# Loading the memory key cache at the memory split, the memory value cache after two value jobs, and one more tile in the spare slot

## What was changed

The spare slot gets a second tile, memv 0, after memk 0; the ring of four holds the other fourteen. memv 0 is loaded behind the eight out tiles and ahead of memk 5. The key cache is issued as soon as the memory is split, before GpSimd's first low part; the value cache is issued after the second memv job, behind the store of the states.

```diff
-RINGS_OF_SLOTS = ((range(FIRST_LATE), range(EARLY_SLOTS)), (MEM[1:], range(EARLY_SLOTS, EARLY_SLOTS + MEM_SLOTS)),
+RINGS_OF_SLOTS = ((range(FIRST_LATE), range(EARLY_SLOTS)), (MEM[1:KB] + MEM[KB + 1:], range(EARLY_SLOTS, EARLY_SLOTS + MEM_SLOTS)),
...
-                  (MEM[0:1], (SLOTS - 1,)))
+                  (MEM[0:KB + 1:KB], (SLOTS - 1,)))
...
-    late = [("memk", i) for i in range(5)] + [("out", j) for j in range(KB)] + [("memk", i) for i in range(5, KB)] + [("memv", i) for i in range(8)]
+    late = [("memk", i) for i in range(5)] + [("out", j) for j in range(KB)] + [("memv", 0)] + [("memk", i) for i in range(5, KB)]
+    late += [("memv", i) for i in range(1, 8)]
...
-        def cache_mem_load(eng):
+        def cache_mem_k_load(eng):
             eng.wait_ge(mem_low, KB)
             eng.dma_start(cmk[:, :, :], A["cache_mem_kT"].rearrange("k p t -> p k t")).then_inc(cm_landed, 16)
-            eng.wait_ge(job_done, JOBS_OF["memk"][0] + 1)
+
+        def cache_mem_v_load(eng):
+            eng.wait_ge(job_done, JOBS_OF["memv"][1] + 1)
             eng.dma_start(cmv[:, :, :], A["cache_mem_v"].rearrange("(m p) c -> p m c", p=P)).then_inc(cm_landed, 16)
...
-            split_low_pool(pool, {("memk", 5): (xres_load,), ("memk", 7): (cache_mem_load,)})
+            cache_mem_k_load(pool)
+            split_low_pool(pool, {("memk", 5): (xres_load,)})
             states_store(pool)
+            cache_mem_v_load(pool)
```

## What the kernel has to compute

```python
mem_n = rmsnorm(mem, p['g_mem'])
mem_k = heads(mem_n @ p['w_ck'], N_X_HEADS)      # prompt: computed here
mem_v = heads(mem_n @ p['w_cv'], N_X_HEADS)
...
def cross_attn(hn, mem_k, mem_v, w_cq, w_co):    # samples: with cache_mem_k, cache_mem_v
    q = heads(hn @ w_cq, N_X_HEADS)
    s = jnp.einsum('bthd,bmhd->bhtm', q, mem_k.astype(q.dtype)).astype(jnp.float32) * (X_HEAD_DIM ** -0.5)
    pr = jax.nn.softmax(s, axis=-1).astype(hn.dtype)
    o = jnp.einsum('bhtm,bmhd->bthd', pr, mem_v.astype(hn.dtype)).reshape(B, T, N_X_HEADS * X_HEAD_DIM)
    return o @ w_co
```

## Baseline

| what | measured |
| --- | --- |
| time, median of 3 runs | 580.2 us (580.06 to 581.82) |
| profiled execution: its own time | 583.02 us |
| its span (core 3, the slowest) | 581.2 us |
| spans of cores 0 to 7 | 572.8, 576.5, 572.1, 581.2, 577.4, 572.8, 569.5, 579.1 us |
| TensorE matmul busy, core 3 | 557.3 us (96%) |
| core 3: memory parts split (last low part ends) | at 307.2 us |
| core 3: loads of the late tiles begin | at 309.7 us |
| core 3: memk 5, low part made on GpSimd | 336.56 to 338.97 us |
| core 3: memk 5, job on TensorE begins | at 340.5 us |
| core 3: first and second memv job end on TensorE | 359.8 us |
| core 3: next memv job begins | at 367.55 us, after a wait of 7.8 us for a low part on VectorE |
| core 7, 320 to 400 us: longest TensorE wait | 9.6 us, line 1298, for the squares on ScalarE |
| cores 0, 1, 2, 4, 5, 6, 320 to 400 us: longest TensorE wait | 2.0, 3.4, 4.7, 7.8, 5.0, 4.6 us |

### Its profile

The page is one execution under the profiler, slowest core; times in us unless marked ns, Lnnn a source line. Parts: engine busy times, 40 slices in busy tenths (PEclk is TensorE's granted clock), DMA queues, the critical chain, the costliest instruction groups (busy, mean ns, idle before and its releaser), DMA issues.

```text
span 581.2 us, 9933 instructions; the slowest of 8 cores (569.5 to 581.2 us)
## 1 busy us (share of the span) xinstructions
PE 557.3 (96%) x4250; PEld 524.3 (90%) x4250; DVE 210.4 (36%) x385; ACT 194.4 (33%) x324; POOL 66.0 (11%) x113
## 2 busy tenths in 40 slices
PE   7999999999999999999999987799999999999995
PEld 6999999997878799586999987799799999999995
DVE  3959830103373734661363370214401222221001
ACT  5974221213362624241653231424322400001002
POOL 0041200001000022200002480030003000000111
PEclk9899999999999999999999999699999999999999
DMA  8632430204514229913005969198219998887701
GB/s 226 221 109 73 131 116 1 73 1 127 186 68 146 73 72 292 346 41 100 10 1 139 344 193 241 56 300 284 73 43 326 341 354 283 287 267 239 261 3 39
DMA packets 27451, 94.24 MB, mean 162 GB/s; under 512 B 4104, under 2 KB 4392, under 8 KB 27408
## 3 DMA queue, kind: packets, MB, share of 16 engines
q1 hardware_dynamic: 22640, 76.00, 40.1%
q0 software_dynamic: 4768, 17.61, 9.7%
HBM read 87.73 MB, written 5.86 MB: 161 GB/s over the span
## 4 chain that ended last, share of the span: by engine, by line
PE 83%; DMA 5%; DVE 4%; issue 4%; ACT 3%; POOL 0%; SPq 0%; DVEq 0%; POOLq 0%; ACTq 0%
PE psum L394 27%; PE psum L406 19%; PE psum L347 14%; DMA w_raw<-in_weights 4%; PE psum L1242 3%; PE psum L698 3%; PE psum L378 2%; PE psum L740 2%; PE psum L725 1%; DMA x_raw<-in_xT 1%; PE psum L852 1%; PE psum L812 1%; PE psum L1477 1%; PE psum L1410 1%; PE psum L1022 1%
## 5 line engine op out<-in xcount | busy, mean ns | idle before, releaser
L406 PE MATMUL psum<-w_hi,x_parts 128*128 128x256 f32 x576 | 105.4, 285 | 1.9 <-DVE ml_k_T L554 1.2
L347 PE MATMUL psum<-x_parts,w_hi 128*128 128x344 f32 x432 | 102.9, 331 | 2.9 <-DVE x_parts L478 2.6
L394 PE MATMUL psum<-gained,w_raw 128*128 128x136 f32 x832 | 97.3, 279 | 0.0
L394 PEld LDWEIGHTS psum<-gained,w_raw 128*128 128x128 f32 x832 | 96.7, 190 | 0.4 <-issue 0.4
L406 PEld LDWEIGHTS psum<-w_hi,x_parts 128*128 128x128 f32 x576 | 89.1, 191 | 3.5 <-DVE ml_k_T L554 1.4
L406 PE MATMUL psum<-w_lo,x_parts 128*128 128x256 f32 x288 | 81.2, 282 | 0.0
L347 PEld LDWEIGHTS psum<-x_parts,w_hi 128*128 128x128 f32 x432 | 75.3, 194 | 5.0 <-DVE x_parts L478 2.1
L309 DVE TENSOR_TENSOR w_lo<-w_raw,w_hi 128x1024 fp32r<-128x1024 f32 x37 | 46.6, 1261 | 88.5 <-ACT w_hi L298 88.3
L298 ACT ACTIVATE w_hi<-w_raw 128x1024 fp32r<-128x1024 f32 x44 | 45.9, 1054 | 88.0 <-DMA w_raw<-in_weights 88.0
L347 PE MATMUL psum<-x_parts,w_lo 128*128 128x344 f32 x192 | 61.8, 322 | 0.0
L406 PEld LDWEIGHTS psum<-w_lo,x_parts 128*128 128x128 f32 x288 | 54.9, 191 | 0.0
(11 more groups left out here) (300 smaller groups left out, 773.7 us busy)
## 6 DMA issues: line engine op xcount, KB each, us to landing
w_raw<-in_weights SPq DMA_DIRECT2D x129, 512.0 KB, 5.2
x_raw<-in_xT SPq DMA_DIRECT2D x8, 516.0 KB, 10.5
bias<-in_prompt_bias POOLq DMA_DIRECT2D x8, 512.0 KB, 4.4
w_raw<-in_weights SPq DMA_DIRECT2D x8, 384.0 KB, 4.5
out_kT_s<-k_T POOLq DMA_DIRECT2D x1, 2064.0 KB, 10.5
k_T<-in_win_kT POOLq DMA_DIRECT2D x1, 2048.0 KB, 16.0
v_rows<-in_win_v POOLq DMA_DIRECT2D x1, 2048.0 KB, 15.0
out_v_s<-v_rows POOLq DMA_DIRECT2D x1, 2048.0 KB, 11.4
```

Of the source, the lines that this page charges most:

```text
L347: mm = nc.tensor.matmul(PS[:, b, 0:CW], view(t, w, KB, P)[:, k], xhl[:, k, part, c], start=(k == 0 and w == 0 and part == 0), stop=(k == K ...
L394: mm = nc.tensor.matmul(PS[:, b, 0:NO], w_raw[s][:, i * P:(i + 1) * P], x(k), start=(k == 0), stop=(k == last))
L406: mm = nc.tensor.matmul(PS[:, b, 0:2 * P], lhs(k, part, jb["part"]), view(t, w, 4, 2 * P)[:, i], start=(k == 0 and w == 0 and part == 0), ...
```

## Expected

TensorE was taken to bound the kernel, starving in the slowest core's memory stage. From 580.2 us, 10.8 (7.8 wait, 3.0 slow running) came off and 2.6 (1.6 wait, 1 lower clock) was added: 572.0 us, range 567.5 to 577.0.

## Measured

New time over old: 0.9889, so faster.

| what | before | after |
| --- | --- | --- |
| median | 580.72 us (580.06 to 581.82, 4 runs) | 574.25 us (573.21 to 575.36, 4 runs) |
| ratio, 95% interval | | 0.9889 [0.9864, 0.9914] |
| profiled execution, own time | 583.02 us | 575.36 us |
| its span (core 3) | 581.2 us | 573.6 us |
| memory stage, core 3 | 65.7 us | 55.4 us |

The change made the kernel 6.5 us faster. "Memory stage" stands here for the time from the first matmul of line 1022 (1023 after; 310.3 us on core 3 before) to the first matmul of the out jobs (376.0 us). It cuts each core's span in three: what goes before (305.3 to 311.4 us in these two profiles), the stage, and the rest, 205.1 to 205.2 us on all eight cores before.

What follows compares the result with a forecast made beforehand.

Steps and rivals of the forecast that it cites:

- The 7.8 us wait: Slowest core, between second and third memv jobs: TensorE's 7.8 us idle for tiles should go once both caches move away.
- 3.0 us more: Behind that wait TensorE ran slowly, 48 matmuls in 8.64 us; 3.0 us should come back, making 10.8 on core 3.
- The other cores were to lose their waits: Core 7, next slowest, loses its 9.6 us wait; cores already near 570 us lose 2 to 5 us each.
- The tile and the rest of the key cache ahead of memory key tile 5: memv 0 and about 0.5 MB of key cache delay memk 5 by 3.1 us; 1.6 us wait, perhaps 1 us lower clock.
- What the slowest core gains in the stage: Core 3's memory stage gain of 10.8 us, less the 2.6 us price, was taken off the kernel's 580.2 us.
- the transfers and not the slot: Memory stage: caches' 2 MB take the tiles' bandwidth; also, memv 0 needing no ring slot, memv 1 to 3 requested one job earlier.

Runs made afterwards that it cites:

- run 48: Not a run label: the words say that TensorE, before the change, had run 48 matmuls in 7.41 us instead of 5.9.

## Afterwards

### Why the prediction was right, and which sizes it missed

The main cause of the measured outcome, as the runs showed it: where the two cache loads stood. Before, these 2 MB on GpSimd's queue ran beside the loads of the memory value tiles and made them late, tiles 2 and 3 on some cores and tile 1 on others. In the slowest core's profile before, tile 3 was split 54.8 us into the memory stage, and TensorE idled 7.8 us; with both caches moved and nothing else, the idle time on that core was 0.6 us and the ratio to the kernel before 0.9887 [0.9854, 0.9920], the same as the whole change's 0.9889 [0.9864, 0.9914].

- The 7.8 us wait was to go: right. The third memory value job followed the second within 0.1 us on that core.
- 3.0 us more were to come back from the clock: right, with 2.7. The two jobs behind the wait took 8.64 us before and 5.91 after. Before, the granted clock was 0.50 from 366 to 372 us, half speed, behind the 7.8 us in which TensorE did nothing.
- The other cores were to lose their waits, 9.6 us on core 7 and 2 to 5 on those near 570 us: right in kind. The memory stage shrank by 10.3, 10.9 and 8.5 us on cores 3, 4 and 7, where it had been longest, and by 1.6 to 3.2 us on the five others, so the spread of the stage over the cores went from 7.6 to 5.2 us.
- The tile and the rest of the key cache ahead of memory key tile 5 were to delay it by 3.1 us and cost 2.6 us of wait and low clock: the delay was 2.6 us on that core and 3.8 on average, and the wait came as named, 1.7 us for GpSimd's low part. With a granted clock of 0.72 from 343 to 349 us the next job ran slowly too (24 matmuls in 4.61 us, 3.02 at full clock), so that it cost 3.3 us. But the prediction took this as a new cost, and it was already paid: before, TensorE had waited 1.8 us at nearly the same place for h_rows, the sample's output rows that VectorE makes, and then run 48 matmuls in 7.41 us instead of 5.9. One wait took another's place. The step that failed is this term: 2.6 us were subtracted where the net was near zero, so the stage gained 10.3 us and not 8.2.
- What the slowest core gains in the stage was taken as the gain of the kernel: missed, the other way. The profiled span fell by 7.6 us and the median by 6.5, for a stage that fell by 10.3. That core started the stage 1.1 us later than before, which varies from core to core (305.3 to 311.1 us before). And behind the stage, 205.2 us long on all eight cores before, it took 206.7 to 206.8 us on three cores after, the slowest one among them: one later memory value job ran at a low clock. In the profile after, core 3, the chain has it behind the small matmuls of the sample's cross attention:

```profile
418.34 0.83 PE psum L1456 x8
419.17 4.57 PE psum L407 x24
```

The same 24 matmuls took 3.00 us before. The two misses partly cancel, and by luck: that is why the forecast of 572.0 us stood as close to 574.25 as it did.

That the mechanism is the transfers and not the slot was open in the prediction, which gave both. Leaving the ring of four as it was cost nothing that the time shows and about 1.5 us in the stage's mean. Bringing back only the key cache behind memory key tile 7 undid about half of the gain: 0.9953 [0.9927, 0.9980], with a wait of 7.5 us on the slowest core. The value cache moved alone gave 0.9940 [0.9918, 0.9961], so with the key cache in the way the slot added nothing. The parts do not add up: with the key cache alone in the way core 3 still waited 4.9 or 7.5 us for its tile, with the value cache alone the cores waited 1.2 to 5.3 us.

How the caches made the tiles late is shown only in part. With the key cache put back, tile 3's load took 14.4 us on core 3, but the key cache itself had landed after the first 7.8 of them. The small stores of the states stand behind the caches on GpSimd's queue, and the last of them landed on core 3 at 364.7 us before and at 353.4 us with both caches moved, ahead of tile 3's request. No run moved the stores alone, so the caches' own bytes and the stores that they pushed back are not separated.

The Trainium skill, "DMA: Bandwidth & Descriptors", section "Issuing engines are not separate DMA queues", says that transfers started by different engines run on the same 16 DMA engines and interleave. The trace agrees: on core 3, tile 3's load from SyncE's queue took 7.0 us with the full change, and 14.4 us when the key cache was issued 2.9 us ahead of it on GpSimd's queue.

### What to carry to other kernels

A large load that is read much later belongs neither where it is handy nor where the queue is first free, but in a stretch in which the next tiles are already there; look for the tile that lands last before an idle TensorE, and at what else is in flight then, small stores queued behind the large load among it. Move all of the rivals at once before judging: with the key cache left in place, only about half of the gain showed. Where a stall goes away in one place, ask which wait already stood at the next one before adding a new cost there, and which core is then the slowest.

### What the runs showed of the hardware that was not expected

- The DMA engines can be fully busy and carry little. On core 3, with the key cache put back but landed since 358.4 us, the share was 1.02 at 90 GB/s from 358 to 362 us; in the full change, with no cache in flight, 0.69 at 72 GB/s from 352 to 356 us; with tiles alone 0.99 to 1.01 at 314 to 319 GB/s. In the first stretch SyncE's queue took about 0.7 us of a DMA engine for a packet, with tiles alone 0.18 (its share of the engines' time divided by its packets). Two tiles or one, and the stores of the states, were in flight in the slow stretches; whether the stores, the second queue or the other cores' traffic is the reason was not tried.
- GpSimd's low parts hold up small work on VectorE. An 8 x 8 operation that took 0.16 us took 5.24 us while two of GpSimd's subtractions ran, and ended with them. The Trainium skill, "SBUF — State Buffer", section "SBUF: two separate sides", says that a VectorE operation with two inputs in SBUF and a GpSimd operation that reads SBUF lock each other out of a shared pair of ports, and that the one that starts first keeps it for its whole instruction. The end at the same tenth of a microsecond agrees. The order of the starts does not, as the records have it: VectorE's begins at 341.28 us and GpSimd's two at 341.76, and it is VectorE's that is held. And it is held through both of GpSimd's, 4.71 us together, which is more than one instruction's worth.
- TensorE's clock fell once without a wait ahead of it: 24 matmuls in 4.57 us instead of 3.0, behind transposes and products with 8 sample rows, on three of eight cores after and on none before. Core 3's granted clock was 1.00 from 416 to 418 us, with TensorE busy all of the 2 us, and 0.63 from 420 to 424 us, so part of that stretch was at the lower level of 1.2 GHz. The same 1.5 us behind the stage came on one to four cores in each of five further profiles, among them the one with only the value cache moved. Why it came on some cores and not on others was not settled.
